# A decoder layer on one core: unread TensorE products, a token chunk taken in turn, predicated copies in the recurrence, and a new order of squares

**Profiler page.** How to read it: one execution, slowest core, us unless ns; L and a number is a source line. 1 busy time by engine, 2 the same in 40 slices (tenths; PEclk the granted TensorE clock), 3 DMA queues, 4 the chain that set the end, 5 groups by cost and what they waited for, 6 DMA issues and landing times. The chain is left out here.

```text
span 3153.2 us, 48874 instructions
## 1 busy us (share of the span) xinstructions
PE 2885.4 (92%) x18173; PEld 2769.1 (88%) x18173; DVE 1554.0 (49%) x3352; ACT 715.5 (23%) x1383; POOL 591.7 (19%) x367
## 2 busy tenths in 40 slices
PE   8999999999599986999989966766999999999998
PEld 7999999999599964999959965556988999999998
DVE  5333222234467628999932758875525222223323
ACT  5111111112223235122111444332023111111111
POOL 0221211123211012122121111122101211112120
PEclk9999999999689958999995986668999999999999
DMA  3121111111223111243253131215311111111111
GB/s 123 41 66 40 53 40 40 40 41 42 88 64 106 46 37 41 95 136 109 100 144 98 42 126 57 76 53 152 97 40 61 45 49 40 40 40 53 53 33 56
DMA packets 239293, 213.02 MB, mean 68 GB/s; under 512 B 26979, under 2 KB 216579, under 8 KB 239043
## 3 DMA queue, kind: packets, MB, share of 16 engines
q1 hardware_dynamic: 230594, 182.58, 19.3%
q10 hardware_dynamic: 4608, 17.30, 1.3%
q0 software_dynamic: 3968, 11.54, 1.3%
HBM read 168.17 MB, written 43.21 MB: 67 GB/s over the span
## 5 line engine op out<-in xcount | busy, mean ns | idle before, releaser
L265 POOL TENSOR_TENSOR ff_wlo<-ff_raw,ff_whi 128x1024 fp32r<-128x1024 f32 x124 | 298.5, 2430 | 1205.2 <-ACT ff_whi L363 1204.7
L559 DVE TENSOR_TENSOR ff_prod<-ff_silu,ff_gu 128x384 f32<-128x384 f32 x132 | 68.8, 521 | 806.8 <-ACT ff_silu L368 806.8
L97 PE MATMUL ff_dn<-ff_ahi,ff_whi 128*128 128x384 f32 (+1 forms) x1056 | 340.4, 322 | 6.6 <-DVE ff_alo L565 3.8
L97 PE MATMUL ff_gu<-front_hhi,ff_whi 128*128 128x384 f32 (+1 forms) x1056 | 340.6, 323 | 2.6 <-DVE front_hlo L503 2.3
L99 PE MATMUL ff_gu<-front_hhi,ff_wlo 128*128 128x384 f32 (+1 forms) x1056 | 339.4, 321 | 0.0
L98 PE MATMUL ff_gu<-front_hlo,ff_whi 128*128 128x384 f32 (+1 forms) x1056 | 339.4, 321 | 0.0
L98 PE MATMUL ff_dn<-ff_alo,ff_whi 128*128 128x384 f32 (+1 forms) x1056 | 339.2, 321 | 0.0
L99 PE MATMUL ff_dn<-ff_ahi,ff_wlo 128*128 128x384 f32 (+1 forms) x1056 | 339.2, 321 | 0.0
L97 PE MATMUL ff_gu<-rear_hhi,ff_whi 128*128 128x384 f32 (+1 forms) x1056 | 338.8, 321 | 0.0
L98 PE MATMUL ff_gu<-rear_hlo,ff_whi 128*128 128x384 f32 (+1 forms) x1056 | 338.5, 321 | 0.0
L99 PE MATMUL ff_gu<-rear_hhi,ff_wlo 128*128 128x384 f32 (+1 forms) x1056 | 338.5, 321 | 0.0
(11 more groups left out here) (324 smaller groups left out, 6258.2 us busy)
## 6 DMA issues: line engine op xcount, KB each, us to landing
ff_raw<-in_ffn_w_gate SPq DMA_DIRECT2D x44, 512.0 KB, 3.7
ff_raw<-in_ffn_w_up SPq DMA_DIRECT2D x44, 512.0 KB, 3.6
ff_raw<-in_ffn_w_down SPq DMA_DIRECT2D x44, 512.0 KB, 3.5
scratch_feat<-sel_stage ACTq DMA_DIRECT2D x32, 528.0 KB, 2.7
sel_raw<-in_w_in SPq DMA_DIRECT2D x28, 512.0 KB, 3.7
merge_gates<-scratch_feat SPq DMA_DIRECT2D x48, 176.0 KB, 2.8
tok_raw<-in_w_in SPq DMA_DIRECT2D x8, 1024.0 KB, 5.6
mix_pages<-in_cache_k SPq DMA_DIRECT2D x64, 128.0 KB, 2.1
```

What stands on the lines that cost most here:

```text
L97: nc.tensor.matmul(out, w_hi, x_hi, start=first, stop=False)
L265: nc.gpsimd.tensor_tensor(wlo[:, u, :], raw[:, u % RAW, :], whi[:, u, :], ALU.subtract).then_inc(w_lo_done, 1)
L559: nc.vector.tensor_tensor(prod[:, 0:w], act_out[:, b, 0:w], gu[:, b, 1, 0:w], ALU.mult).then_inc(prod_done, 1)
```

**Old kernel.**

| stretch, us from the start | what runs there | TensorE busy, us | VectorE busy, us | granted clock |
|---|---|---|---|---|
| 800 to 840 | end of the norm, start of the token projections | 10.86 | 20.21 | 0.63 |
| 840 to 880 | the narrow token chunk | 40.00 | 12.73 | 0.50 |
| 1000 to 1040 | wide token chunks | 37.52 | 32.51 | 1.00 |
| 1120 to 1160 | index scores of the samples | 33.95 | 10.62 | 0.50 |
| 1680 to 1720 | sample attention | 40.00 | 5.39 | 0.50 |
| 1960 to 2000 | recurrence | 21.49 | 35.27 | 0.63 |
| 2120 to 2160 | end of the recurrence, start of the merge | 19.65 | 11.61 | 0.56 |
| 2360 to 2400 | start of the second feed-forward | 33.08 | 33.73 | 0.87 |

**Reference program.**

```python
def _layer(x, ...):
    x = x + 0.5 * _swiglu(_rms_norm(x, ffn1_norm), ffn1_w_gate, ffn1_w_up, ffn1_w_down)
    h = _rms_norm(x, mix_norm)
    q, k, v, qi, ki, wi, hq, hf, hi, hg, ga, gr = _split_cols(h @ w_in)
    ...
    att = attend(q, k, v, qi, ki, wi)
    rec, S = _hgrn2_branch(hq, hf, hi, hg, lb, s0, hg_norm)
    merged = jax.nn.sigmoid(ga) * (att @ w_branch_attn) + jax.nn.sigmoid(gr) * (rec @ w_branch_hgrn)
    x = x + merged @ w_out
    x = x + 0.5 * _swiglu(_rms_norm(x, ffn2_norm), ffn2_w_gate, ffn2_w_up, ffn2_w_down)

def _gla_recurrence(q, k, v, logf, s0):
    G = jnp.cumsum(gc, axis=2)
    o_inter = jnp.einsum('bhtk,bhkv->bhtv', qc * jnp.exp(G), S)
    A = sum over k of q[t,k] * exp(G[t,k] - G[s,k]) * k[s,k],  s <= t
    o = o_inter + A @ v
    S = exp(G_last) * S + (k * exp(G_last - G)).T @ v
```

**Change tried.** Four things change. (1) `idle_products` issues 128x128 products of the identity with itself into a PSUM tile; nothing reads them. They stand ahead of the first waits of a stage, and in the recurrence also ahead of each chunk. (2) The narrow token chunk has two steps first, and its other seven stand one by one among the steps of the next two chunks. (3) In the recurrence the levels' products cover only the query columns that a level uses, predicated copies place them into a zeroed matrix, and the level of distance 1 uses the forget gate itself, so its exponentials and distances fall away; the scaling of q moves into the gain of the norm. (4) ScalarE's squares of the last column group, and VectorE's variance of it, come earlier at the end of the first feed-forward.

```diff
+def idle_products(nc, out, ident, count):
+    for _ in range(count):
+        nc.tensor.matmul(out, ident[:, :], ident[:, :], start=True, stop=True)
...
                 inverse_root(NCH + 1)
-                h_hi(NCH + 1)
-                square(NCH + 2)
+                square(NCH + 2, range(0, 6))
+                h_hi(NCH + 1, (0,))
+                square(NCH + 2, range(6, KD))
+                h_hi(NCH + 1, (1,))
...
                 h_lo(e + 1, 0)
+                variance(e + 2)
                 h_lo(e + 1, 1)
-                variance(e + 2)
@@ second feed-forward, ahead of the sums @@
+                idle_products(nc, gu[:, 1, 1, 0:P], ident, 10)
...
-GROUPS = [(0,), (1, 2), (3, 4), (5, 6), (7,), (8,)]
-STEPS = [(c, n) for group in GROUPS for n in range(TT) for c in group]
+GROUPS = [(3, 4), (5, 6), (7,), (8,)]
+STEPS = [(0, 0), (0, 1)] + [(c, n + 2 * (c == 0)) for n in range(TT) for c in (1, 2, 0) if n + 2 * (c == 0) < TT]
+STEPS += [(c, n) for group in GROUPS for n in range(TT) for c in group]
-LOAD_AT = {0: 2, 3: 3, 11: 4, 21: 5, 29: 6, 37: 7, 47: 8}
-SPLIT_AT = {0: 1, 3: 2, 13: 3, 18: 4, 31: 5, 36: 6, 49: 7, 54: 8}
+LOAD_AT = {0: 2, 3: 3, 18: 4, 24: 5, 29: 6, 37: 7, 47: 8}
+SPLIT_AT = {0: 2, 13: 3, 23: 4, 31: 5, 36: 6, 49: 7, 54: 8}
@@ token projections @@
+            idle_products(nc, proj[:, 3, 0:P], ident, 12)
             for m in range(M):
...
             hi(0)
+            hi(1)
...
             turn(0)
@@ index scores @@
+            idle_products(nc, big[:, 0:P], ident, 24)
             pe.wait_ge(wide_lo_done, 1)
@@ index scores, ahead of the sum over heads @@
+            idle_products(nc, turned[:, 0, 0:P], ident, 16)
             pe.wait_ge(sel_in, 16)
@@ sample attention, ahead of the turned weights @@
+            idle_products(nc, turned[:, 0, 0:P], ident, 22)
             for f in range(4):
...
-                    nc.vector.tensor_tensor(kept[0:w, ls, 0:w], pairs[0:w, i % 3, ls.start - 4 * x:4, 0:w], masks[0:w, ls, 0:w],
-                                            ALU.mult).then_inc(kept_done, 1)
...
-                    nc.vector.tensor_tensor(kept[:, 0:4, :], kept[:, 0:4, :], kept[:, 4:8, :], ALU.add).then_inc(folded, 1)
-                    nc.vector.tensor_tensor(kept[:, 0:2, :], kept[:, 0:2, :], kept[:, 2:4, :], ALU.add).then_inc(folded, 1)
-                    nc.vector.tensor_tensor(attn[:, n % 2, :], kept[:, 0, :], kept[:, 1, :], ALU.add).then_inc(attn_done, 1)
...
+                    for j, (y, lo, c) in enumerate(products_of(n, x)):
+                        product, mask = pairs[0:w, i % 3, lo:lo + c], masks[0:w, (y - 1) * HD:(y - 1) * HD + c]
+                        wait(dve, placed, placed_through(h, i - 1) + j)
+                        if y < NL:
+                            place = nc.vector.copy_predicated(half(at, y, 1), blocks(mask, y), blocks(product, y))
+                        else:
+                            place = nc.vector.copy_predicated(at, mask, product)
+                        place.then_inc(placed, 1)
...
-                q = qL[:, NL - 1, COLS[u]]
-                nc.vector.tensor_scalar(q, q, float(P) ** -0.5, None, ALU.mult).then_inc(q_ready, 1)
...
-                        distances(*after, (6, 7))
+                        distances(*after, (6,))
...
-                    for y in range(max(lv, 4 * x), 4 * x + 4):
-                        last = nc.tensor.matmul(pairs[0:w, i % 3, y - 4 * x, 0:w], kL[:, y, tile(n)], qL[:, y, tile(n)],
+                    for y, lo, c in products_of(n, x):
+                        moving = qL[:, y - 1, n * HD:n * HD + c] if y < NL else q[:, tile(n)]
+                        last = nc.tensor.matmul(pairs[0:w, i % 3, lo:lo + c], kL[:, min(y - 1, LATE), tile(n)], moving,
                                                 start=True, stop=True)
...
                 U = 2 * h + u
@@ recurrence, each unit @@
+                idle_products(nc, kd_ps[:, P:2 * P], ident, 12)
...
+                turn(h, first)
                 pair_products(h, first)
-                turn(h, first)
                 states(h, first)
                 for n in CHUNKS_OF[u]:
                     if n < end:
+                        idle_products(nc, kd_ps[:, P:2 * P], ident, 8)
+                        turn(h, n + 1)
                         pair_products(h, n + 1)
-                        turn(h, n + 1)
                     outputs(h, n)
@@ recurrence, ahead of the first unit @@
+            idle_products(nc, kd_ps[:, P:2 * P], ident, 48)
             heads(pe, unit)
@@ merge @@
+            idle_products(nc, out_ps[:, 3, 0:P], ident, 14)
             body(0, 0, 0, True)
```

More of the change, by code:

```diff
@@ L319, in keep_y_hi, with square @@
                         "p (a b) -> p a b", b=P)[:, :, 0:width(n)], ACT.Copy).then_inc(y_hi_kept, 1)
-            def square(e):
+            def square(e, which=range(KD)):
                 c = e % NCH
-                for k in range(KD):
+                for k in which:
                     if e >= NCH:
@@ L344, in inverse_root, with h_hi @@
                 nc.scalar.activation(root[:, 0:w], root[:, 0:w], ACT.Exp, scale=-0.5).then_inc(rooted, 1)
-            def h_hi(e):
+            def h_hi(e, which=(0, 1)):
                 c = e % NCH
@@ L350, in h_hi @@
                     act.wait_ge(gu_done, QS * LAST + 2 * c + 2)
-                for h in range(2):
+                for h in which:
                     act.wait_ge(scaled, 2 * (e - E0) + h + 1)
@@ L2027 @@
 NL = len(LEVELS) + 1
+LATE = NL - 2
 UW = SEQ // 2 + NS
@@ L2051, in recurrence @@
         tiny = s.sb("tiny", [P, 1])
-        decay = s.sb("decay", [P, NL, UW])
-        qL = s.sb("qL", [P, NL, T])
-        kL = s.sb("kL", [P, NL, T])
+        logf = s.sb("logf", [P, T])
+        decay = s.sb("decay", [P, LATE, UW // 2])
+        q = s.sb("q", [P, T])
+        qL = s.sb("qL", [P, NL - 1, T // 2])
+        kL = s.sb("kL", [P, LATE + 1, T])
         hv = s.sb("hv", [P, TT, P])
@@ L2070, in recurrence @@
         reset = s.sb("reset", [P, T])
-        masks = s.sb("masks", [P, NL, P])
+        masks = s.sb("masks", [P, (NL - 1) * HD + P], I32)
         own = s.sb("own", [NS, DB])
@@ L2078, in recurrence @@
         lsum = s.sb("lsum", [P, HG])
-        gain = s.sb("gain", [P, 1])
-        pairs = s.ps("pairs", [P, 3, 4, P])
+        gain = s.sb("gain", [P, 2])
+        pairs = s.ps("pairs", [P, 3, 512])
         o_ps = s.ps("o_ps", [P, 512])
@@ L2125, in halves_through, with placed_through @@
             return HALVES * h + min(2 * n + 2, HALVES)
+        def placed_through(h, i):
+            return (4 * HALVES - 1) * h + min(4 * i + 4, 4 * HALVES - 1)
         def halves_of(n):
@@ L2143, in heads, with heads_one_by_one @@
             both(HG - 1, last=True)
+        def heads_one_by_one(unit):
+            for h in range(HG):
+                unit(h, 0, (h, 1), (h - 1, 1) if h else None)
+                unit(h, 1, (h + 1, 0) if h + 1 < HG else None, (h, 0))
         def tile(n):
@@ L2158, in within, with side_by_side, blocks, products_of @@
         def within(n, u):
-            return slice(0, span(n, u).stop - span(n, u).start)
+            return slice(0, (span(n, u).stop - span(n, u).start) // 2)
+        def side_by_side(n, u):
+            lo = COLS[u].start // 2
+            return slice(lo, lo + within(n, u).stop)
+        def blocks(x, n):
+            return x.rearrange("p (n b) -> p n b", b=LEVELS[n - 1])
+        def products_of(n, x):
+            w = P if n < TILES else NS
+            levels = range(1, 5) if x == 0 else range(5 if n < TILES else NL - 2, NL)
+            out = [(y, i * w // 2, w // 2) for i, y in enumerate(levels)]
+            return out + [(NL, len(out) * w // 2, w)] * x
         @block.sync
@@ L2169, in load_f @@
             def load_f(h, u):
-                wait(sp, G_ready, 2 * h + u - 1)
+                wait(sp, qL_ready, (NL - 1) * (2 * h + u - 1))
                 feat(8, h, u, f, f_loaded)
@@ L2175, in load @@
                 wait(sp, pairs_done, halves_through(h - 1, CHUNKS_OF[u][-1]))
-                feat(12, h, u, kL[:, NL - 1, :], k_loaded)
-                feat(0, h, u, qL[:, NL - 1, :], q_loaded)
+                feat(12, h, u, kL[:, LATE, :], k_loaded)
+                feat(0, h, u, q, q_loaded)
                 wait(sp, o_done, chunks_through(h - 1, u))
@@ L2203, in _ @@
             load_f(0, 1)
-            sp.dma_start(masks[:, :, :], level_masks).then_inc(masks_in, 16)
-            sp.dma_start(gain[:, :], hg_gain).then_inc(gain_in, 16)
+            sp.dma_start(masks[:, :], level_masks.bitcast(I32)).then_inc(masks_in, 16)
+            sp.dma_start(gain[:, 0:1], hg_gain).then_inc(gain_in, 16)
             sp.dma_start(own[:, :], owner).then_inc(own_in, 16)
@@ L2264, in unit @@
                     gated(*before)
[L2266 to L2270, removed]
+            for n in range(1, LATE + 1):
+                nc.gpsimd.memset(half(kL[:, n - 1, 0:span(n, 1).stop], n, 1), 0.0)
```

(51 more changed lines are left out.)

60 lines of the change are left out of this document (23 added, 37 removed).

**Predicted.** TensorE is busy 92% of the span, but its granted clock and VectorE were taken to set the pace; recurrence 40, squares 4, stage starts 4 and token start 20 us sum to 68 us, giving 3083 us, range 3050 to 3112.

**Outcome.** Run time went down by 1.2%.

The changed kernel takes 3121.06 us (median of four runs, 3103.47 to 3123.3), the kernel before on the same chip 3155.64 us; the ratio is 0.988 (0.984 to 0.992). It is faster by 1.2%, about half of what was forecast. The profiled execution took 3122.59 us, with a span of 3120.9 us.

What follows compares the result with a forecast made beforehand.

Steps and rivals of the forecast that it cites:

- the term of the recurrence: Recurrence, about 1877 to 2127 us: copies, other work off VectorE and a raised clock together save 40 us.
- the other terms: Outside the recurrence: token start 20 us, earlier squares 4 us, starts of merge, sample softmax and second feed-forward 4 us.
- 26 us for the copies: Recurrence: VectorE's masks and folds, 2.9 us for each of 32 chunks, become predicated copies of 2.1 us with waits.
- 11 us for other work taken off VectorE: Recurrence: the last level's distances (about 1 us a unit) and the scaling of q (0.43 us) fall away.
- VectorE and TensorE alternate here, so nearly all of it lies on the path.: Recurrence: nearly all of VectorE's savings, 26 us and another 11, shorten the kernel.
- 8 unread products a chunk give most of that back: 3 us net.: Recurrence: clock raised from about 0.7 shortens pair products VectorE waits 30 us for; unread products leave 3 us.
- The way to the other side: Recurrence: clock stays near half, some 320 unread products outgrow TensorE's idle time, 40 us lost, about 3170 us; slower 0.04.
- The token chunk: Token projections: seven narrow steps at full clock among wide ones, 17 us less; unread products ahead of two, 3 us more.
- The new order of squares: End of the first feed-forward: the earlier squares bring 4 us.
- The unread products at the starts of merge, sample softmax and second feed-forward: Starts of these three stages: together 4 us.
- This work did not raise the clock, so I expect 24 products ahead not to hold it.: Index scoring: clock stays at 0.50 for some 60 us, no gain; if it does hold, the kernel ends near 3060 us.

**Why the prediction was wrong.**

The forecast was 3083 us, in a range of 3050 to 3112 us; the kernel took 3121 us. Its direction was right and its size was not: of a forecast gain of 68 us, 34.6 us came. The miss is the term of the recurrence, for which 40 us were forecast and the traces show 5.6 us (292.6 to 287.0 us); the other terms brought 26.7 us in the traces, 24.5 us by the kernel with the recurrence of before put back, instead of 28.

In the recurrence TensorE forms a matrix for each chunk of tokens at 8 levels (the level products), and VectorE brings the levels together, before the change with masks and sums, now with predicated copies. "Unread products" are the added products of the identity that nothing reads. The 40 us were 26 us for the copies, 11 us for other work taken off VectorE, nearly all of it taken to lie on the path, and 3 us net from the unread products. Measured from one trace each, the 34.4 us that are missing are made up so:

| part of the recurrence's term | forecast, us | measured, us |
|---|---|---|
| VectorE's savings, at the clock of before (0.71 and 0.70) | 37 | 25.9 |
| clock lost by the narrower level products | 0 | -15.4 |
| unread products (inside the scatter of traces) | 3 | -2.5 |
| the same code in two traces (292.6 and 295.0) | 0 | -2.4 |

- **The main cause: the halved level products took away clock, 15.4 us.** In the changed recurrence seven of a chunk's eight level products run over 64 query columns instead of 128. They are no shorter for that: seven of them took 1.67 us at full clock and 3.09 us at the lower level, over 128 columns 1.73 and 3.19 us, and loading the weights takes as long (3.14 us at the lower level). But the granted clock was lower. With the unread products of the recurrence taken out, it was 0.61 with 64 columns; with the same products run over their columns twice it was 0.70, and the recurrence was 15.4 us shorter (269.1 instead of 284.5 us). The mirror holds: with the recurrence of before put back, without unread products in it, half the columns brought the clock from 0.71 to 0.60 and the kernel from 3131.2 to 3145.0 us. The prediction feared a low clock in its rival, but no step of it asked what narrower products do to the clock. The changed kernel with its unread products and twice the columns was not run; what the width is worth at its clock of 0.84 stays open.
- **"VectorE and TensorE alternate here, so nearly all of it lies on the path."** This is the step of the prediction that failed. Of two engines that alternate, only one got quicker, and the other got slower: with the changed recurrence and no unread products in it, at a clock of 0.61, VectorE waited 35.8 us for level products, 30.4 us before, and the stage was 10.5 us shorter than with the recurrence of before (295.0 to 284.5 us), not 37. Even at the clock of before, with the columns twice, it was 25.9 us shorter. VectorE's busy time in the stage had then fallen by 33.3 us (217.0 to 183.7 us), so some 4 of the 37 us were never saved and some 7 were saved off the path; which waits hold those 7 was not taken apart.
- **The sizes on VectorE.** The copies were well sized: they take 65.0 us where masks, folds and sum took 90.8 us, 25.8 us less against 26 forecast. A chunk's copies cost 7 x 0.247 + 0.301 = 2.03 us, against an estimate of 1.85 and of 2.1 with waits. The other 11 us were too high by the 4 us above.
- **"8 unread products a chunk give most of that back: 3 us net."** They gave back a little more than all of it. In the changed recurrence 368 unread products (some 320 in the prediction) took 106.0 us of TensorE and the clock was 0.84 with them, 0.61 without; the kernel without them took 3117.6 us, with them 3121.1 us, a difference inside the uncertainty. In the recurrence of before the same products cost 12.5 us (3131.2 to 3143.7 us), with the clock at 0.71 and 0.85. Where one head ends and the next begins, 12 of them stand ahead of the level products: 4.26 us out of a wait of VectorE of 7.49 us.
- **The way to the other side**, that the clock would stay near half in the recurrence in spite of the unread products and the kernel would take 3170 us, did not come: the clock was 0.84.
- **The token chunk: nearly right for the turn, wrong for the start.** 17 us were forecast for taking the narrow chunk in turn with wide ones, and the stage became 14.5 us shorter; at full clock from 845 us on, the seven narrow steps did not pull it down. The 3 us for the unread products ahead did not come: the clock was 0.76 for a moment and 0.51 during the two narrow steps.
- **The rest.** The new order of squares was sized at 4 us; the first token product started 7.1 us earlier, of which 5 to 6 us are its own, as 1.9 us were there before it in one trace, and another trace had 5.6 us in all. The unread products at the starts of merge, sample softmax and second feed-forward were sized at 4 us; the two parts of the trace that hold the last two of these starts gained 0.9 us each, and the merge's own start was not taken apart. Index scoring, put at nothing, gained 3.3 us. All that lies outside the recurrence brought 24.5 us (with the recurrence of before put back, 3131.2 against 3155.7 us), where the prediction had 28.
- **Index scoring: "This work did not raise the clock, so I expect 24 products ahead not to hold it."** In the profiled execution that was so, 0.50 through the scores of the samples. It does not always hold, as is told below.

The unread products raised the clock (0.61 to 0.84), but the busy time that the profile prints did not go with it: with 64 columns TensorE was busy for 181.6 us of 240 at a clock of 0.61, with 128 columns for 150.7 us of 220 at 0.70. The Trainium skill, "TensorE: Matmul & The Clock Gate", section "What's actually happening", says that the clock gate follows how busy TensorE has been of late. The direction agrees with the unread products; for the two widths the printed busy time points the other way, and the measurement decides.

**What to carry to other kernels.**

Before products are made narrower, look at what sets their pace. Here it was the weight loads: half the columns saved 0.06 of 1.73 us, and the clock of the stage fell from 0.70 to 0.61. Read the granted clock of the stage before and after such a change, and try the products at their full width on repeated columns. Unread products are a price paid on TensorE itself (106.0 us here); see first whether useful width gives the clock for less, and keep them off the place where another engine waits for the next product.

**What the hardware showed beyond that.**

In the stage of the index scores the same instructions ran at either level of the clock. In the changed kernel's trace, the scores of the samples from 1105 to 1150 us:

```profile
1105.00:1150.00 45.00, 45.00 (x159) 35.56 (x158) 8.19 (x12) 13.97 (x24) 7.33 (x13) 0.50 0.00 1
```

and in that of the kernel without unread products in the recurrence and with its level products over their columns twice, which has the same code in this stage:

```profile
1105.00:1150.00 45.00, 38.52 (x238) 31.16 (x238) 12.27 (x16) 19.54 (x32) 13.88 (x17) 0.93 0.10 24
```

The clock was 0.93, and the stage took 105.1 us from its first unread product to its last product instead of 124.7 us. That is 19.6 us, and it is near the gap in that kernel's four runs: 3086.2 and 3088.0 us with a mean clock of 0.943 and 0.944, 3102.2 and 3104.9 us with 0.936. The last two are to be compared with the 3117.6 us of the kernel without the doubling, and are 14 us below it, which is near the 15.4 us of the recurrence. Runs with such a step down in time and up in clock were 6 of the 40 of kernels with unread products ahead of this stage (one of the changed kernel's four, 3103.47 us at 0.957 against 0.946), and none of the 30 of the kernel before. Only one of them was traced; that the others have the same cause is argued from their size, and that the 24 unread products make the difference was not tested by taking them out alone.
